# The two expert tables laid out by the second key index, and loaded four panels at a time

### What does this kernel compute?

```python
def chunk(xc):                      # 128 tokens at a time
    q = (xc @ wq).reshape(PEER_CHUNK, PEER_HEADS, 2, PEER_HALF)
    s = jnp.einsum('thpd,hpnd->thpn', q, keys)
    s_top, i_top = lax.top_k(s, PEER_TOPK)
    ...
    cand_i = (i_top[:, :, 0, :, None] * PEER_N_KEYS + i_top[:, :, 1, None, :]).reshape(...)
    best_s, best_pos = lax.top_k(cand_s, PEER_TOPK)
    eid = jnp.take_along_axis(cand_i, best_pos, axis=-1)
    w = jax.nn.softmax(best_s.astype(jnp.float32), axis=-1).astype(xc.dtype)
    act = jax.nn.gelu(jnp.einsum('thkd,td->thk', jnp.take(u_tab, eid, axis=0), xc), approximate=False)
    return jnp.einsum('thk,thkd->td', w * act, jnp.take(v_tab, eid, axis=0))
```

### What was edited?

Both tables are stored as [second index j][first index i][token] for the 384 dense columns, with the sparse tile's GELU values in a tail of their own, so partition j's rows for consecutive panels i lie side by side. Two ring slots of four panels each take the place of four slots of one; one load brings 768 KB, in one run of 6,144 bytes per partition. The order of the sync engine's queue changes accordingly: the load of the next four panels is issued once the previous user of its slot has been multiplied (`z_ready`). ScalarE writes each GELU panel by two transfers (384 columns and 128) where there was one. The picks' element numbers change, and the row number for `peer_v` is formed separately.

```diff
-            def load_wg(i, u):
-                sp.dma_start(w_ring[:, u, 0:ND], w_d[bass.ds(i * 4 + u, 1), :, 0:ND]...).then_inc(wg_in[u], 16)
-                sp.dma_start(ge_ring[:, u, 0:ND], ge_d[bass.ds(i * 4 + u, 1), :, 0:ND]...).then_inc(wg_in[u], 16)
+            def load_wg(first, slot):
+                sp.dma_start(w_ring[:, slot, :, :], w_rows[:, first, :]).then_inc(wg_in[slot], 16)
+                sp.dma_start(ge_ring[:, slot, :, :], ge_rows[:, first, :]).then_inc(wg_in[slot], 16)
...
-            with sp.Fori(1, NK // 4) as i:
-                for u in range(4):
-                    load_dyn(i, EV, u)
-
-                    sp.wait_ge(z_ready, i * 4 + (u - 4 + 1))
-                    load_wg(i, u)
+            with sp.Fori(0, NK // 8 - 1) as i:
+                for c in (4, 8):
+                    for u in range(4):
+                        load_ev(i, c, u)
+                        if u == 1:
+                            sp.wait_ge(z_ready, i * 8 + c)
+                            load_wg(bass.ds(i * 8 + (c + 4), 4), c // 4 % 2 ^ 1)
...
-                act.dma_start(ge_d[bass.ds(i * 4 + u, 1)].rearrange("a p n -> (a p) n"), ge_slot[:, u, :]).then_inc(ge_out[u], 16)
+                at = bass.ds(i * 4 + u, 1)
+                act.dma_start(ge_rows[:, at, :].rearrange("p a n -> p (a n)"), ge_slot[:, u, 0:ND]).then_inc(ge_out[u], 16)
+                act.dma_start(ge_tail[:, at, :].rearrange("p a n -> p (a n)"), ge_slot[:, u, ND:T]).then_inc(ge_out[u], 16)
...
-                sp.dma_start(w_d[rows_, :, 0:ND].rearrange("i j t -> j i t"),
+                sp.dma_start(w_rows[:, rows_, :],
...
-                pick(dve.scalar_tensor_tensor(eid[:, at_], ij[:, 0, at_], float(NK), ij[:, 1, at_], ALU.mult, ALU.add))
+                pick(dve.scalar_tensor_tensor(vals[:, a_], ij[:, 0, a_], float(NK), ij[:, 1, a_], ALU.mult, ALU.add))
+                picked()
+                pick(dve.tensor_scalar(vals[:, a_].bitcast(U32), vals[:, a_], float(EV * P), None, ALU.add))
+                pick(dve.scalar_tensor_tensor(eid[:, at_], ij[:, 1, at_], float(NK), ij[:, 0, at_], ALU.mult, ALU.add))
...
             def weigh(n):
-                slot = n % 4
-                dve.wait_ge(wg_in[slot], (n // 4 + 1) * 32)
+                slot, at = n // 4 % 2, n % 4
+                dve.wait_ge(wg_in[slot], (n // 8 + 1) * 32)
```

More of the change, by code:

```diff
@@ L133 @@
 assert A_FOLD + 8 * P <= A_KEYS and A_KEYS + HP * P <= 16384 and A_GE + 4 * T <= ARENA
-A_WR, A_GR, A_Z = 0, 4 * T, 8 * T
+A_WR, A_GR, A_Z = 0, 8 * ND, 18 * ND
 A_VROW = A_V1
+assert A_Z + 2 * ND <= A_VROW
 A_CW = A_GE + 4 * T
@@ L252, in build @@
         ge_out = [sem(f"ge_out{i}") for i in range(4)]
-        wg_in = [sem(f"wg_in{i}") for i in range(4)]
+        wg_in = [sem(f"wg_in{i}") for i in range(2)]
         z_ready, zhi_ready, zlo_ready, y_done, y1_ready, fold_g, fold_s = sems("z_ready zhi_ready zlo_ready y_done y1_ready fold_g fold_s")
@@ L301, in build @@
         picks_made = []
-        w_ring, ge_ring, z = area(A_WR, 4, T), area(A_GR, 4, T), area(A_Z, 2, T)
+        w_ring, ge_ring, z = area(A_WR, 2, 4, ND), area(A_GR, 2, 4, ND), area(A_Z, 2, ND)
+        w_flat, ge_flat = w_d.rearrange("i j t -> (i j t)"), ge_d.rearrange("i j t -> (i j t)")
+        TAIL = NK * P * ND
+        w_rows = w_flat[0:TAIL].rearrange("(j i t) -> j i t", i=NK, t=ND)
+        ge_rows = ge_flat[0:TAIL].rearrange("(j i t) -> j i t", i=NK, t=ND)
+        ge_tail = ge_flat[TAIL:NK * P * T].rearrange("(j i t) -> j i t", i=NK, t=P)
         q2 = area(A_Q2, 8, T)
@@ L417, in _ @@
                     load_dyn(i, WQ, u)
-            def load_wg(i, u):
-                sp.dma_start(w_ring[:, u, 0:ND], w_d[bass.ds(i * 4 + u, 1), :, 0:ND].rearrange("a p n -> (a p) n")).then_inc(wg_in[u], 16)
-                sp.dma_start(ge_ring[:, u, 0:ND], ge_d[bass.ds(i * 4 + u, 1), :, 0:ND].rearrange("a p n -> (a p) n")).then_inc(wg_in[u], 16)
+            def load_wg(first, slot):
+                sp.dma_start(w_ring[:, slot, :, :], w_rows[:, first, :]).then_inc(wg_in[slot], 16)
+                sp.dma_start(ge_ring[:, slot, :, :], ge_rows[:, first, :]).then_inc(wg_in[slot], 16)
             for done in scattered:
                 sp.wait_ge(done, 16 * PH * TOPK)
-            for u in range(4):
-                sp.wait_ge(ge_out[u], 16)
-                load_wg(0, u)
+            for done in ge_out:
+                sp.wait_ge(done, 32)
+            load_wg(slice(0, 4), 0)
             for u in range(4):
@@ L432, in _, with load_ev @@
             for done in ge_out:
-                sp.wait_ge(done, 16 * (NK // 4))
-            with sp.Fori(1, NK // 4) as i:
-                for u in range(4):
-                    load_dyn(i, EV, u)
-                    sp.wait_ge(z_ready, i * 4 + (u - 4 + 1))
-                    load_wg(i, u)
+                sp.wait_ge(done, 32 * (NK // 4))
+            load_wg(slice(4, 8), 1)
+            def load_ev(i, c, u):
+                sp.wait_ge(lo_ready, i * 8 + (EV + c + u - RAW + 1 - U))
+                sp.dma_start(raw[:, (EV + c + u) % RAW, :],
+                             panels[bass.ds(i * 8 + (EV + c + u), 1)].rearrange("a p n -> (a p) n")).then_inc(landed[(EV + c + u) % RAW], 16)
+            with sp.Fori(0, NK // 8 - 1) as i:
[5 more added lines that the diff above has]
+                            load_wg(bass.ds(i * 8 + (c + 4), 4), c // 4 % 2 ^ 1)
+            for u in range(4):
+                load_ev(NK // 8 - 1, 4, u)
             sp.wait_ge(z_ready, NK)
@@ L1195, in gelu @@
                 if not isinstance(i, int) or i:
-                    act.wait_ge(ge_out[u], i * 16)
+                    act.wait_ge(ge_out[u], i * 32)
                 act.activation(ge_slot[:, u, :], ps[:, u, :], ACT.Gelu).then_inc(bank_free, 1)
                 act.wait_ge(bank_free, i * 4 + (4 + r_of(EU) + u + 1))
-                act.dma_start(ge_d[bass.ds(i * 4 + u, 1)].rearrange("a p n -> (a p) n"), ge_slot[:, u, :]).then_inc(ge_out[u], 16)
+                at = bass.ds(i * 4 + u, 1)
+                act.dma_start(ge_rows[:, at, :].rearrange("p a n -> p (a n)"), ge_slot[:, u, 0:ND]).then_inc(ge_out[u], 16)
+                act.dma_start(ge_tail[:, at, :].rearrange("p a n -> p (a n)"), ge_slot[:, u, ND:T]).then_inc(ge_out[u], 16)
             def soft_exp(h):
@@ L1848, in token_picks @@
                 w = best[:, h * TT:(h + 1) * TT, :]
-                pick(dve.scalar_tensor_tensor(eid[:, at_], ij[:, 0, at_], float(NK), ij[:, 1, at_], ALU.mult, ALU.add))
+                a_ = slice(h * HK + DT * TOPK, (h + 1) * HK)
+                pick(dve.scalar_tensor_tensor(vals[:, a_], ij[:, 0, a_], float(NK), ij[:, 1, a_], ALU.mult, ALU.add))
+                picked()
+                pick(dve.tensor_scalar(vals[:, a_].bitcast(U32), vals[:, a_], float(EV * P), None, ALU.add))
+                pick(dve.scalar_tensor_tensor(eid[:, at_], ij[:, 1, at_], float(NK), ij[:, 0, at_], ALU.mult, ALU.add))
                 picked()
@@ L1852, in token_picks @@
                     a_ = slice(h * HK + t * TOPK, h * HK + (t + 1) * TOPK)
-                    pick(dve.tensor_scalar(offs[:, a_], eid[:, a_], float(T), token[:, t:t + 1], ALU.mult, ALU.add))
+                    pick(dve.tensor_scalar(offs[:, a_], eid[:, a_], float(ND if t < DT else P), token[:, t:t + 1], ALU.mult, ALU.add))
                 dve.wait_ge(soft_e, h + 1)
@@ L1860, in token_picks @@
                 picked()
-                a_ = slice(h * HK + DT * TOPK, (h + 1) * HK)
-                pick(dve.tensor_scalar(vals[:, a_].bitcast(U32), eid[:, a_], float(EV * P), None, ALU.add))
                 pick(dve.tensor_copy(w_pick[:, h * TOPK:(h + 1) * TOPK], w[:, DT, :]))
@@ L1903, in _ @@
             for t in range(1, TT):
-                pick(dve.tensor_scalar(token[:, t:t + 1], token[:, 0:1], float(t * P), None, ALU.add))
+                pick(dve.tensor_scalar(token[:, t:t + 1], token[:, 0:1], float(t * P if t < DT else TAIL), None, ALU.add))
             for h in range(PH):
@@ L1924, in weigh @@
             def weigh(n):
-                slot = n % 4
-                dve.wait_ge(wg_in[slot], (n // 4 + 1) * 32)
+                slot, at = n // 4 % 2, n % 4
+                dve.wait_ge(wg_in[slot], (n // 8 + 1) * 32)
                 if n >= 2:
                     dve.wait_ge(zlo_ready, n - 1)
-                dve.tensor_tensor(z[:, n % 2, 0:ND], w_ring[:, slot, 0:ND], ge_ring[:, slot, 0:ND], ALU.mult).then_inc(z_ready, 1)
+                dve.tensor_tensor(z[:, n % 2, 0:ND], w_ring[:, slot, at, :], ge_ring[:, slot, at, :], ALU.mult).then_inc(z_ready, 1)
             def z_lo(n):
@@ L2181, in _ @@
             for done in ge_out:
-                pool.wait_ge(done, 16 * (NK // 4))
+                pool.wait_ge(done, 32 * (NK // 4))
             for s in range(TOPK):
```

### What does the profiler show before the change?

The page is one execution under the profiler, slowest core; times in us unless marked ns, Lnnn a source line. Parts: engine busy times, 40 slices in busy tenths (PEclk is TensorE's granted clock), DMA queues, the critical chain, the costliest instruction groups (busy, mean ns, idle before and its releaser), DMA issues.

```text
span 2600.5 us, 34732 instructions
## 1 busy us (share of the span) xinstructions
PE 2495.9 (96%) x11828; PEld 2093.6 (81%) x11828; DVE 1721.7 (66%) x3134; ACT 928.4 (36%) x1299; POOL 738.9 (28%) x646
## 2 busy tenths in 40 slices
PE   8999999998999999999999999999999888999998
PEld 4877877686887888888788999999998756788786
DVE  4887769688566777677722588878787595444434
ACT  4223853623233333333333333333334264222222
POOL 0000000000037555556565366666650000000000
PEclk9999999998999999999999999999999989999999
DMA  6222913254234444444454799999994201222221
GB/s 250 96 75 102 328 41 129 96 195 162 81 122 142 143 145 141 147 145 146 134 210 129 249 353 344 356 333 350 340 354 162 80 1 58 89 97 97 90 97 64
DMA packets 177219, 433.56 MB, mean 167 GB/s; under 512 B 32752, under 2 KB 81904, under 8 KB 176752
## 3 DMA queue, kind: packets, MB, share of 16 engines
q1 hardware_dynamic: 123888, 331.61, 37.5%
q0 software_dynamic: 34816, 67.41, 7.3%
q10 hardware_dynamic: 18432, 33.56, 3.4%
HBM read 371.48 MB, written 61.01 MB: 166 GB/s over the span
## 4 chain that ended last, share of the span: by engine, by line
PE 84%; DVE 11%; ACT 2%; issue 2%; DMA 1%; POOL 0%; ACTq 0%; SPq 0%; DVEq 0%
PE ps L465 17%; PE ps L467 17%; PE ps L466 17%; PE ps L790 8%; PE ps L791 8%; PE ps L792 8%; PE ps L703 2%; DVE wlo L1356 2%; DVE ar L1409 1%; PE ps L687 1%; PE ps L535 1%; DVE ar L2031 1%; DVE tiny L2035 1%; PE ps L695 1%; ACT whi L916 1%
## 5 line engine op out<-in xcount | busy, mean ns | idle before, releaser
L1356 DVE TENSOR_TENSOR wlo<-raw,whi 128x1024 fp32r<-128x1024 f32 x426 | 521.5, 1224 | 580.0 <-ACT whi L916 578.7
L2178 POOL DMA_INDIRECT w_scratch<-ar x384 | 407.4, 1061 | 1004.6 <-issue 837.7
L916 ACT ACTIVATE whi<-raw 128x1024 fp32r<-128x1024 f32 x424 | 448.8, 1059 | 669.5 <-PE ps L792 406.1
L465 PE MATMUL ps<-b_hi,whi 128*128 128x512 f32 x1328 | 520.2, 392 | 9.8 <-DVE wlo L1356 8.2
L467 PE MATMUL ps<-b_hi,wlo 128*128 128x512 f32 x1328 | 518.3, 390 | 0.0
L466 PE MATMUL ps<-b_lo,whi 128*128 128x512 f32 x1328 | 518.0, 390 | 0.0
L790 PE MATMUL ps<-a_hi,whi 128*128 128x384 f32 x1024 | 345.7, 338 | 14.7 <-DVE a_lo L1933 14.7
L791 PE MATMUL ps<-a_lo,whi 128*128 128x384 f32 x1024 | 344.3, 336 | 0.0
L792 PE MATMUL ps<-a_hi,wlo 128*128 128x384 f32 x1024 | 344.2, 336 | 0.0
L465 PE MATMUL ps<-a_hi,whi 128*128 128x512 f32 x816 | 325.8, 399 | 8.9 <-DVE wlo L1356 7.2
L466 PE MATMUL ps<-a_lo,whi 128*128 128x512 f32 x816 | 319.1, 391 | 0.0
(11 more groups left out here) (273 smaller groups left out, 3086.2 us busy)
## 6 DMA issues: line engine op xcount, KB each, us to landing
raw<-panels SPq DMA_DIRECT2D x430, 512.0 KB, 3.4
gelu_scratch<-ar ACTq DMA_DIRECT2D x128, 256.0 KB, 2.1
w_scratch<-rstd SPq DMA_DIRECT2D x32, 768.0 KB, 11.0
ar<-w_scratch SPq DMA_DIRECT2D x128, 192.0 KB, 4.3
ar<-gelu_scratch SPq DMA_DIRECT2D x128, 192.0 KB, 5.5
ar<-mod SPq DMA_DIRECT2D x32, 512.0 KB, 5.3
ar<-panels SPq DMA_DIRECT2D x3, 2048.0 KB, 21.0
w_scratch<-ar POOLq DMA_INDIRECT x384
```

Of the source, the lines that this page charges most:

```text
L465: pe.matmul(bank, w_h, hi[:, k, :], start=(k == 0), stop=False)
L916: act.activation(whi[:, u % SPLIT, :], raw[:, u % RAW, :], ACT.Copy).then_inc(hi_ready, 1)
L1356: dve.tensor_tensor(wlo[:, u % SPLIT, :], raw[:, u % RAW, :], f32(whi[:, u % SPLIT, :]), ALU.subtract).then_inc(lo_ready, 1)
L2178: nc.gpsimd.indirect_dma_start(experts, bass.IndirectOffsetOnAxis(offs[:, k:k + 1], 0), vals[:, k:k + 1], None)\
```

### How long did it take before?

| | before |
|---|---|
| median of 3 executions | 2600.06 us (2599.4 to 2602.38) |
| the profiled execution | 2602.25 us, span 2600.5 us |
| PE, PEld, DVE, ACT, POOL busy | 96%, 81%, 66%, 36%, 28% |
| second stage (EV) | first matmul at 1442.5 us, last starts near 1992 us |
| loads in it, median to landing | `peer_v` panel 512 KB 5.3 us; `w_d` 192 KB 4.3 us; `ge_d` 192 KB 5.5 us |
| DMA packets in the whole program | 177219, of which 81904 under 2 KB |

### What happened to the run time?

Run time went up by 0.56%.

The change made the kernel slower: 2615.68 us median (2612.78 to 2618.11) against 2600.97 us, a ratio of 1.0056 with a 95% interval of 1.0045 to 1.0066. The profiled execution of the kernel after has a span of 2615.9 us, 15.4 us more than before.

| | before | after | difference |
|---|---|---|---|
| second stage begins | 1443.0 us | 1451.2 us | +8.2 us |
| second stage, first to last start | 549.8 us | 555.5 us | +5.7 us |
| from there to the end of the span | 607.7 us | 609.2 us | +1.5 us |

What follows compares the result with a forecast made beforehand. TensorE was taken to bound the second expert stage, busy 292.87 of 300 us. Sooner gathers would return up to 7 us, 4 us net of bursts, with the first stage and zero fill at nothing: 2596 us, range 2584 to 2606.

Steps and rivals of the forecast that it cites:

- The second write is off TensorE's path: First expert stage: a second write per GELU panel was held to lie off TensorE's path and counted as nothing.
- The added VectorE operations and the zero fill cost nothing: First stage's few short VectorE operations, off TensorE's path, and the zero fill's longer runs, where nothing waits: counted as nothing.
- Longer runs lower the DMA share, so the gathers land sooner: Second expert stage: 6 KB runs in place of 1.5 KB lower DMA share; gathers land sooner, 4 us net gain.
- The counter-argument (bursts crowd out the gathers): Head boundaries, second stage: bursts of long runs make each of seven waits grow 2 us, time 2614 us; slower: 0.18.
- TensorE waits 26.4 us for the weighted panel, of which 22 us lie at head boundaries: Second stage: 14.7 us on matmuls plus 11.7 us on weight loads; some 22 us begin with VectorE's gather waits.
- the gain of 1 us in each of seven heads: Second stage head boundaries: a gather landing 1 us sooner in each of seven heads gives back up to 7 us.
- The loads of the tables are hardly waited for: Second stage: table loads cost VectorE only 1.0 us in two waits, so shortening them pays nothing directly.

### Why was the prediction wrong?

The main cause of the 14.7 us has two parts of about equal order, and neither is the layout of the tables. **Some 8 us are the second write of each GELU panel**, which ScalarE issues: with that second write alone put into the kernel before, it took 2609.57 us against 2601.33. **Some 6 us are the grouping of the table loads**, with which the gathers for the sparse rows land later: with the old layout and grouped loads alone the kernel took 2607.11 us. By the medians the two add up to 8.2 + 5.8 = 14.0 us; by the ratios, 1.0024 and 1.0022 against 1.0056, to 12 of 14.6 us. The prediction's steps, in short, and what became of each:

- **The second write is off TensorE's path; counted as nothing.** This step failed, and it is the larger term. ScalarE is only a third busy in that stage, and no stall of TensorE there is for the written data, but a second transfer takes a median of 0.53 us of ScalarE's stream to issue. Behind it stands the split of the next weight panel, from which VectorE makes the low part that TensorE waits for. Between GELU and the next split it was 0.47 us before and 1.10 us after at one panel in the middle of the stage. VectorE does its work of finding the picks between these low parts, so a split that it gets later pushes that work and the next low part back: at one place, near 820 us, it began the low part 1.6 us behind the end of GELU in the kernel before and 2.1 us behind it in the kernel after, in both over 8 us of pick work followed ahead of the next low part, and TensorE's stall for that one grew from 2.5 to 3.2 us. The low part came late 14 times in place of 6, and the second stage began 8.2 us later. Moving that one issue to the sync engine, with all else of the change kept, brought the begin of the second stage from 1451.2 back to 1444.6 us, though the median only from 2615.68 to 2611.78 us; some of what is left there stays open. The Trainium skill, "DMA: Bandwidth & Descriptors", section "Issuing engines are not separate DMA queues", says that transfers begun on several engines save only the time on the sequencer to initiate them, "which is usually small relative to the DMA itself". This trace agrees that an issue has a price (medians of 0.34 us for the first of the two and 0.53 us for the second) and shows that the small thing can be the larger part of the cost.
- **The added VectorE operations and the zero fill cost nothing.** The runs bear this out within their resolution: with these operations kept and the second write moved to the sync engine, TensorE's waits for the low part in the first stage are 6.6 us, 6.1 before. The zero fill had no run of its own; the first GELU write starts at 738.7 us before and at 739.0 after.
- **Longer runs lower the DMA share, so the gathers land sooner.** The first half held, the second failed. The share fell from 0.97 to 0.92 of the DMA engines between 1500 and 1800 us, yet the row gathers landed at 7.4 us median instead of 6.2, and VectorE waited 24.7 us for the GELU gathers instead of 17.5, each issued as far ahead of the wait as before. TensorE's stalls there grew by 2.8 us, and some 3 us more went with the lower granted clock behind them. With the GELU gathers issued 24 rows ahead of their use in place of 16 the wait is gone, and so is the price: the stage takes 534.6 us with grouped loads and 535.2 us with single ones. A mean share over 300 us says nothing of the moment at which a gather is issued: four panels of both tables leave at once, 1.5 MB. That the gathers share the engines with this burst is the likely reason; the order of the sync engine's queue changed with it, and no run separates the two. The counter-argument (bursts crowd out the gathers) had been seen; it was given too little weight. That its time, 2614 us, comes near the measured one is luck: it had each of seven waits grow by 2 us, where they grew by 1 us on average, and it had the second write at nothing. For many small transfers the Trainium skill, "DMA: Bandwidth & Descriptors", section "Rules for kernel authors", says "Coalesce into one large transfer". The landing times agree, 768 KB in 6.8 us against 192 KB in 4.4, but here a small transfer's latency was waited for.
- **TensorE waits 26.4 us for the weighted panel, of which 22 us lie at head boundaries.** This term was mis-sized: the matmul's wait and its weight load's wait are the same stall seen twice. The stalls at head boundaries were 10.7 us, in three places; VectorE's other four waits (0.5 to 0.9 us) did not reach TensorE, so the gain of 1 us in each of seven heads could have come in three heads only. Issuing the GELU gathers eight rows earlier took their wait out of the kernel before and shortened the stage by 549.8 - 535.2 = 14.6 us, which is these stalls and, for the rest, the spells of lower granted clock that follow stalls (0.98 in the stretch from 1700 to 1900 us before, where two of them lie).
- **The loads of the tables are hardly waited for.** Right: with the earlier gathers, single and grouped loads gave 535.2 and 534.6 us, although with the grouped ones the panels of `peer_v` landed at 10.0 us.

### What carries over to other kernels?

Count what a changed layout does to the writer before what it does to the reader: a second small transfer is a second issue in the stream of the engine that writes, and the operation behind it may feed the bottleneck (8 us here). When loads that nobody waits for are made larger, look for the small transfers that somebody does wait for: a lower mean DMA share can come with a longer wait. And issue the small ones earlier first; eight rows of lead were worth 12 us here (2601.49 to 2589.61 us), while regrouping the large loads only cost time.

### What did the hardware show that was not expected?

- The second of two transfers issued back to back by ScalarE took longer to issue than the first: a median of 0.53 us (up to 0.73) against 0.34 us. The same shows in the kernel before with only the write split (0.51 us), so it is not the new layout. This is the row of the kernel after (min/median/max in ns):

```profile
L1218 ACTq DMA_DIRECT2D gelu_scratch<-ar x128: 338/532/726, 739.4 to 1447.6; - x128
```

- Most of the longer stalls cost more than their length, but not all. The windows of the kernel after behind the stall near 1617 us, which lasted 4.0 us, have a mean granted clock of 0.68 for 9 us, a mean between the levels of 1.2 and 2.4 GHz, and then 1.00 again; behind the stall of 3.0 us at the corresponding boundary of the kernel before it stayed at 1.00. Behind the two other long stalls of either kernel (3.6 and 4.2 us before, 3.8 and 4.1 us after) the mean over 20 us was 0.91 each time. The windows of the kernel after:

```profile
1620.50:1629.50 9.00, 8.76 (x36) 8.77 (x37) 5.83 (x8) 2.08 (x4) 6.44 (x6) 0.68 0.84 277
1630.00:1636.50 6.50, 6.50 (x39) 6.50 (x38) 5.51 (x8) 1.96 (x3) 3.13 (x3) 1.00 0.72 243
```

- A stride of 196,608 bytes between partitions in device memory cost the reads nothing that shows: single loads from the new layout landed at 4.5 us (`w_d`) and 5.4 us (`ge_d`), against 4.4 and 5.5 us from the old.
